# A streaming encoder layer on eight cores: an opening ring of eleven buffers, three tiles loaded earlier, four squares on GpSimd

## The chip, the cores and the metric

The kernel runs on the eight cores of one Trainium2 chip, as one launch. The cores work on their own rows and exchange nothing. The metric is the device time of the slowest core in microseconds, the median of three runs. Engines are named TensorE (PE; its weight loads PEld), VectorE (DVE), ScalarE (ACT), GpSimd (POOL) and SyncE (SP), which issues most of the DMAs.

## The reference

One layer of a trunk. Each row of `x` (2048 prompt rows, and 8 streams of 16 new rows) goes through an adaLN modulation and RMS norm, one projection into pooling columns, queries, keys, values and forget logits, causal attention with a forget bias, a pooling mixer, an output projection, and then a squared-ReLU MLP. The part that the change touches is the start:

```
mod = jax.nn.silu(c) @ w_mod + b_mod
sh1, sc1, g1, sh2, sc2, g2 = jnp.split(mod, 6, axis=-1)
h = modulate(rms_norm(x), sh1, sc1)      # rms_norm needs mean(x * x) of every row
proj = h @ w_in                          # u, q, k, v and the forget logits
logf = jax.nn.log_sigmoid(f_logit + b_f)
```

Every core needs the forget logits and the inverse norms of all 2048 rows, since the forget bias is a cumulative sum over the whole sequence; it makes queries for two own tiles of 128 rows and one stream, and keys and values for all tiles that its queries see.

## The kernel before, in words

The work has two stages: mixing (norm, projections, attention, output projection) and channel mixing (the MLP). Float32 operands are split for TensorE into a high part (ScalarE copies with rounding) and a low part (VectorE subtracts), and each product is made of three: high by high, high by low, low by high.

The mixing stage has an opening, written out by hand for each engine (`opening_loads`, `opening_act`, `opening_dve`, `opening_pe`, `opening_pool`), and then a loop of steps (`range(STEPS)`) that streams tiles of keys and values. The order on each engine is the order of the code; semaphores hold it to the other engines.

**The ring of the opening.** `LOADS` is a list of 38 loads of 512 KB: eight chunks `sc` of the modulation's scale columns, pieces 0 to 3 of the weights `wq` of pooling inputs and queries, eight chunks `sh` of the shift columns, pieces 4 to 7 of `wq`, and the tiles `x` 2 to 15. Load n goes into buffer n modulo `RING`, and `load_first` (L447) lets SyncE wait until load n - RING has been used: a chunk by its product with the conditioning vectors (`mod_used`), a piece by VectorE's split (`w_ready`), a tile by the sums of its group of four (`f_summed`). With `RING = 8` piece 4 follows `sh` 0, and tile 12 follows tile 4. The eight buffers lie in the regions `values` and `early`, 32 KB of each partition.

**TensorE's order in the opening** (`opening_pe`, L902): the scale chunks; the projection of the two own tiles on the first 512 columns, `project(0, 0)` and `project(0, 1)`, 24 products of 512 columns each (L921); the shift chunks (L105); `project(1, 0)`, two turns of the modulation rows (L911), `project(1, 1)`, with the pieces 4 to 7; then `sums(0)`, the projections of 66 extra rows, `sums(1)`, `sums(2)`, `sums(3)`. A `sums(q)` takes four tiles: 64 small products with the forget weights (L944), then 64 products of the squared tiles with a constant (L950), for which all four squares of the group must be there. The squares (`square`, L569) are ScalarE's; the four buffers `sq` are reused by every group, so those of group q wait for the sums of group q - 1.

**What stands around the last group.** SyncE issues tiles 4 to 11 in `opening_loads`; then the first four weight loads of the stream (`FIRST[0:4]`), the extra rows, two more weight loads, tiles 12 to 15, `FIRST[6:]` and thirteen small loads, and then goes into the loop, where the stream tiles come first (L1389). ScalarE makes the squares of tiles 12 to 15 as the last thing of its opening, behind the first splits of the stream's weights (L1504) and two query norms. VectorE meanwhile makes low parts of these weights (L1623), evicts the projections from PSUM (L798 to L803) and computes the query norms (L700 to L719); in step 0 it splits the first stream tile (L1627) and reads the sums of all tiles (L818), and in step 1 it evicts the first streamed tile of 66 rows (L1693). GpSimd, after its last opening DMA, scales the stream tiles (L1438), one step's tiles at a time. In step 1 it first sends rows of that eviction to memory, so the next tiles' scaling stands behind it.

Of the kernel before, what the change touches and what calls it, by code (L numbers as in the profile page):

```python
# [7 lines left out]
ALU = mybir.AluOpType  # L8
# [4 lines left out]
P = 128  # L13
D = 1024
KT = D // P
SEQ = 2048
SLOTS = SEQ // P
# [140 lines left out]
KIB = 1024  # L158
# [95 lines left out]

    return sum(2 if BLOCKS[n // HG][0] == 0 else 1 for n in range(u))

RING = 8
PIECES_W = 8
LOADS = ([("sc", k) for k in range(KT)] + [("wq", p) for p in range(4)] + [("sh", k) for k in range(KT)]
         + [("wq", p) for p in range(4, PIECES_W)] + [("x", s) for s in range(2, SLOTS)])  # L260
# [20 lines left out]
def mixing(nc, t, keep, O, sems):  # L281


    at = Places(nc.sbuf_base)
    R_RAW = 6
    UR = 2
    with ExitStack() as ctx:
        bank = [ctx.enter_context(nc.psum_tensor(f"bank{i}", [P, W], F32)) for i in range(8)]

        tiles = Shelf(nc, "q_", at.weights, 64 * KIB)  # L290
        w_hi0, w_lo0 = tiles.put("w_hi", [P, KT, 2 * W], F32R), tiles.put("w_lo", [P, KT, 2 * W], F32R)
        tiles = Shelf(nc, "q_", at.weights + 16 * KIB, 8 * KIB)
        xn, bias0 = tiles.put("xn", [EXT, D]), tiles.put("bias", [P, 2 * W])
        tiles = Shelf(nc, "q_", at.weights + 40 * KIB, 8 * KIB)
        bias_e0, qsq = tiles.put("bias_e", [XROWS, 2 * W]), tiles.put("qsq", [P, ATT])
        tiles = Shelf(nc, "q_", at.weights + 56 * KIB, 8 * KIB)
        y0, rst, f, fa = (tiles.put(n, [P, W]) for n in ("y0", "rst", "f", "fa"))
# [4 lines left out]
        sq = lambda j: (sq23 if j >= 2 else sq01)[:, j % 2]  # L302
        tiles = Shelf(nc, "q_", at.raw, 12 * KIB)
        x_own = [tiles.put(f"x_own{i}", [P, KT, P]) for i in range(2)]
        x_ext, wf = tiles.put("x_ext", [P, KT, EXT]), tiles.put("wf", [P, KT, FCOLS])
        tiles = Shelf(nc, "q_", at.values, 32 * KIB)
        raw0 = [tiles.put(f"raw{i}", [P, KT, P]) for i in range(RING)]
        v0 = Shelf(nc, "q_", at.early + 9 * KIB, 2 * KIB).put("v", [P, W])
        tiles = Shelf(nc, "q_", at.bias + 2 * KIB, 4 * KIB)
        wf1 = tiles.put("wf1", [P, KT, FCOLS])  # L310
# [2 lines left out]
        tiles = Shelf(nc, "q_", at.late, 10 * KIB)  # L313
# [3 lines left out]
        tiles = Shelf(nc, "q_", at.late + 10 * KIB, 5 * KIB)  # L317
# [119 lines left out]
        def loaded(engine, what, i):  # L437

            n = LOADS.index((what, i))
            engine.wait_ge(raw0_in[n % RING], 16 * (n // RING + 1))  # L440
# [24 lines left out]
        def opening_loads(sp):  # L465
            sp.dma_start(cond[:], t["cT"]).then_inc(Q["c_in"], 16)
            for k in range(KT):
                load_first(sp, "sc", k)
                if k == 0:
                    sp.dma_start(keep.ident[:], t["ident"]).then_inc(Q["setup_in"], 16)  # L470
                    sp.dma_start(keep.bmT[:], t["b_modT"]).then_inc(Q["setup_in"], 16)
                    sp.dma_start(wf[:], t["w_f"]).then_inc(Q["setup_in"], 16)
                if k == 5:
                    for i in range(2):
                        sp.dma_start(x_own[i][:], t["xt"][i]).then_inc(own_in[i], 16)
            for what, i in LOADS[KT:LOADS.index(("x", 2))]:
                load_first(sp, what, i)
            sp.dma_start(x_ext[:], t["xt_ext"]).then_inc(Q["x_ext_in"], 16)
            load_first(sp, "x", 2)
            load_first(sp, "x", 3)  # L480
            for to, src in ((qg[:], t["q_gain"].broadcast_to([P, HD])), (gain[:], t["k_gain"].broadcast_to([P, HD])),
                            (picks[:], t["picks"]), (bf4[:], t["b_f4"]), (tri, t["tri"])):
                sp.dma_start(to, src).then_inc(Q["consts_in"], 16)
            for s in range(4, 12):
                load_first(sp, "x", s)

        def opening_loads_late(sp):
# [48 lines left out]
        def opening_pool(pool):  # L536
            wide = keep.part(1, 0).unsqueeze(2).broadcast_to([P, KT, P])
            pool.wait_ge(Q["scaled"], 1)
            for i in range(2):
                for half in range(2):  # L540
                    k = slice(4 * half, 4 * half + 4)
                    pool.wait_ge(Q["x_squared"], i + 1)
                    pool.tensor_tensor(x_own[i][:, k, :], x_own[i][:, k, :], wide[:, k, :], ALU.mult).then_inc(Q["x_scaled"], 1)
            pool.wait_ge(Q["biased"], 4)
            pool.wait_ge(Q["x_ext_in"], 16)
            scale_extra(pool, x_ext, keep).then_inc(Q["ge_scaled"], 1)
            for c in range(2):
                cols = slice(c * W, (c + 1) * W)
                pool.wait_ge(Q["e_out"], c + 1)
                pool.dma_start(t["shift"][:, cols], ext0[SHIFT_P:EXT, cols]).then_inc(shift_out0, 16)  # L550
            pool.wait_ge(Q["x_bank_out"], 2)
            pool.dma_start(t["shift_f"], ext_f[SHIFT_S:SHIFT_S + 1, :]).then_inc(shift_out0, 16)
            for c in range(2):
                cols = slice(c * W, (c + 1) * W)
                pool.wait_ge(shift_out0, 48)
                pool.dma_start(bias_e0[0:HALO_A, cols], t["shift"][1:2, cols].broadcast_to([HALO_A, W])).then_inc(bias0_in, 16)
                pool.dma_start(bias_e0[HALO_A:XROWS, cols], t["shift"][0:1, cols].broadcast_to([XROWS - HALO_A, W])).then_inc(bias0_in, 16)
            pool.dma_start(bias_f[:], t["shift_f"].broadcast_to([NEW, FCOLS])).then_inc(bias0_in, 16)

        logs = [0]  # L560

# [7 lines left out]
        def square(act, s):  # L569
            src = x_own[s] if s < 2 else buffer("x", s)  # L570
            if s < 2:
                act.wait_ge(own_in[s], 16)
            else:
                loaded(act, "x", s)
            if s >= 4:
                act.wait_ge(Q["f_summed"], s // 4)
            act.activation(sq(s % 4), src[:], ACT.Square).then_inc(Q["x_squared"], 1)
# [6 lines left out]
        def opening_act(act, split_first):  # L584
            def split_w(p):
                loaded(act, "wq", p)
                k, c = of_piece(p)
                act.activation(w_hi0[:, k, c], piece_raw(p), ACT.Copy).then_inc(Q["w_hi_ready"], 1)

            def mod_rows():  # L590
                for j in range(2):
                    act.activation(rows0[32 * j:32 * j + 2, :], ps_x[32 * j:32 * j + 2, 0:2 * P], ACT.Copy).then_inc(Q["rows_out"], 1)

            act.preload_act_table_set(TABLE_SET)
            act.wait_ge(Q["c_in"], 16)
            act.activation(e[:], cond[:], ACT.Exp, scale=-1.0).then_inc(Q["silu"], 1)
            square(act, 0)
            square(act, 1)
            act.wait_ge(Q["mod_used"], KT)
            act.wait_ge(Q["rows_zero"], 1)  # L600
            mod_rows()
            for i in range(2):
                for half in range(2):
                    act.wait_ge(Q["x_scaled"], 2 * i + half + 1)
                    k = slice(4 * half, 4 * half + 4)
                    act.activation(g_hi[:, i, k, :], x_own[i][:, k, :], ACT.Copy).then_inc(Q["g_hi_ready"], 1)
                split_w(2 * i)
                split_w(2 * i + 1)
            for p in range(4, PIECES_W):
                split_w(p)  # L610
            act.wait_ge(Q["mod_used"], 2 * KT)
            act.wait_ge(Q["turned"], 1)
            mod_rows()
            square(act, 2)
            square(act, 3)
            act.wait_ge(Q["ge_scaled"], 1)
            act.activation(ge_hi[:], x_ext[:], ACT.Copy).then_inc(Q["ge_hi_ready"], 1)
            act.wait_ge(Q["squares_in"], 1)
            root(act, ya[:], va[:], 1.0, 0.0, Q["rooted"])
            for s in range(4, 8):  # L620
                square(act, s)
            for c, b in enumerate((ps_x, ps_e)):
                act.wait_ge(Q["bias_spread"], c + 1)
                act.activation(bias0[:, c * W:(c + 1) * W], b[:], ACT.Copy).then_inc(Q["bias_copied"], 1)
            for s in range(8, 12):
                square(act, s)
            split_first(0, 4)
            act.wait_ge(Q["xn_in"], 16)
            act.activation(xn[:], xn[:], ACT.Square, accum_out=ve[:]).then_inc(Q["row_squared"], 1)
            act.wait_ge(Q["row_squared"], 1)  # L630
            root(act, ye[:], ve[:], 1.0 / D, keep.eps[0:EXT], Q["rooted"])
            for n in range(2):
                act.wait_ge(Q["uq_ready"], n + 1)
                if n:
                    act.wait_ge(Q["q_reduced"], n)
                act.activation(qsq[:], q_rows[n], ACT.Square).then_inc(Q["q_squared"], 1)
                split_first(4 + 2 * n, 6 + 2 * n)
                if n:
                    act.wait_ge(Q["q_normed"], n)
                norm_root(act, n)  # L640
            for s in range(12, SLOTS):
                square(act, s)

        def late_act(act, i):
            if i == 0:
# [722 lines left out]
        def _(sp):  # L1368
# [39 lines left out]
            sp.wait_ge(Q["cols_summed"], 2)  # L1408
            for item in FIRST[4:6]:
                load(item)  # L1410
            for s in range(12, SLOTS):
                load_first(sp, "x", s)
            for item in FIRST[6:]:
                load(item)
            opening_loads_late(sp)
# [797 lines left out]
```

## Time and profile before

| | before |
|---|---|
| median of 3 runs (range) | 923.11 us (917.86 to 923.37) |
| profiled execution, its time | 919.85 us |
| its span, slowest core | 918.1 us |
| busy share PE, DVE, ACT, POOL | 87%, 59%, 45%, 9% |
| spans of the eight cores | 898.0 to 918.1 us |

The span runs from the first to the last instruction of the slowest core; the time of the execution has the launch around it. The shares are means over the whole span, in which the opening, the streamed attention and the MLP have different limits. The chain of waits on the page goes back through the MLP's products on TensorE (L2068 and L2055) and stops where the second stage begins, so it shows nothing of the opening; that has to be read from the timeline and from the idle times of TensorE.

### The profile page before, as it was taken

The numbers are of one execution on the slowest core, as the hardware profiler recorded it, in microseconds if no ns is written. First come the engines' busy times: TensorE is split into PE (matmuls) and PEld (weight loads), VectorE is DVE, ScalarE is ACT, GpSimd is POOL, SyncE is SP. The second block draws the span as 40 slices with busy tenths as digits, with TensorE's granted clock in tenths as the row PEclk, the third lists the DMA queues.
The fourth block names the chain that finished last, engine by engine and source line by source line (L and its number), as shares of the span: only waits on it lengthen the run. The fifth ranks groups of instructions, "written<-read, shape, count | busy, mean of one in ns | idle before, by whom it ended". The sixth has DMA issues, their size and how long they took to land. (4 is left out here: it accounts for less than half of the span.)

```text
span 918.1 us, 15406 instructions; the slowest of 8 cores (898.0 to 918.1 us)
## 1 busy us (share of the span) xinstructions
PE 795.4 (87%) x5705; PEld 669.0 (73%) x5705; DVE 540.2 (59%) x1292; ACT 411.3 (45%) x914; POOL 86.2 (9%) x120
## 2 busy tenths in 40 slices
PE   2579666899997999899969999996587799999998
PEld 0357554568676877677747787885587799999998
DVE  0421458727567765666636765678784766664443
ACT  1332533515445654454525554663522555543331
POOL 0200122203150001100002000000005100000000
PEclk9989877879997999999989999999569799999999
DMA  8864823454343455676978857675810355545553
GB/s 251 262 215 170 221 79 128 114 148 133 95 120 92 132 160 162 169 199 175 233 185 203 237 140 232 170 210 131 247 49 1 106 174 180 197 141 174 176 177 104
DMA packets 69967, 149.02 MB, mean 162 GB/s; under 512 B 9878, under 2 KB 23879, under 8 KB 67717
## 3 DMA queue, kind: packets, MB, share of 16 engines
q1 hardware_dynamic: 48693, 116.09, 41.3%
q10 hardware_dynamic: 19792, 29.80, 13.9%
q0 software_dynamic: 1408, 2.15, 0.7%
q8 instruction: 46, 0.75, 0.3%
q14 instruction: 28, 0.23, 0.1%
HBM read 137.00 MB, written 11.00 MB: 161 GB/s over the span
## 5 line engine op out<-in xcount | busy, mean ns | idle before, releaser
L1800 PE MATMUL bank<-t_w_hi,t_x_hi 128*128 128x512 f32 x384 | 163.3, 425 | 0.0
L1800 PE MATMUL bank<-t_w_lo,t_x_hi 128*128 128x512 f32 x384 | 153.3, 399 | 0.0
L1800 PE MATMUL bank<-t_w_hi,t_x_lo 128*128 128x512 f32 x384 | 153.3, 399 | 0.0
L1800 PEld LDWEIGHTS bank<-t_w_hi,t_x_hi 128*128 128x128 f32 x384 | 74.6, 194 | 25.5 <-issue 7.1
L1800 PEld LDWEIGHTS bank<-t_w_hi,t_x_lo 128*128 128x128 f32 x384 | 74.1, 193 | 17.2
L1800 PEld LDWEIGHTS bank<-t_w_lo,t_x_hi 128*128 128x128 f32 x384 | 74.4, 194 | 13.4 <-issue 0.5
L1623 DVE TENSOR_TENSOR t_w_lo<-t_raw,t_w_hi 128x512 fp32r<-128x512 f32 x72 | 48.8, 693 | 48.9 <-ACT t_w_hi L1504 48.8
L2068 PE MATMUL c_ps_d<-c_a_lo,c_dn_hi 128*128 128x272 f32 x256 | 74.3, 290 | 0.0
L2068 PE MATMUL c_ps_d<-c_a_hi,c_dn_lo 128*128 128x272 f32 x256 | 73.8, 288 | 0.0
L2068 PE MATMUL c_ps_d<-c_a_hi,c_dn_hi 128*128 128x272 f32 x256 | 73.7, 288 | 0.0
L2018 DVE TENSOR_TENSOR c_dn_lo<-c_dn_raw,c_dn_hi 128x1024 fp32r<-128x1024 f32 x32 | 39.2, 1225 | 43.7 <-ACT c_dn_hi L1977 43.7
L1597 ACT ACTIVATE t_probs<-t_probs,least 128x128 f32<-128x128 f32 (+2 forms) x84 | 46.1, 551 | 34.3 <-DVE least L1728 32.8
L1580 ACT ACTIVATE t_ksplit<-t_kvn 128x256 fp32r<-128x256 f32 x48 | 20.0, 417 | 92.2 <-DVE t_kvn L1712 92.2
L1847 PE MATMUL bank<-t_v,t_pT 128*128 128x128 f32 x408 | 59.9, 295 | 0.9 <-DVE O L1748 0.9
L1977 ACT ACTIVATE c_dn_hi<-c_dn_raw 128x1024 fp32r<-128x1024 f32 x32 | 33.9, 1059 | 55.8 <-PE c_ps_d L2068 55.8
L1858 PE MATMUL bank<-ident_r,t_ksplit 128*128 128x128 f32 x192 | 23.8, 249 | 38.2 <-DVE t_ksplit L1714 38.2
L1858 PEld LDWEIGHTS bank<-ident_r,t_ksplit 128*128 128x128 f32 x192 | 21.4, 144 | 48.3 <-DVE t_ksplit L1714 44.0
L1847 PEld LDWEIGHTS bank<-t_v,t_pT 128*128 128x128 f32 x408 | 54.6, 208 | 1.1 <-DVE t_pT L1733 1.0
L1557 ACT ACTIVATE t_kT<-bank 128x512 fp32r<-128x512 f32 x48 | 28.5, 594 | 55.6 <-PE bank L1858 30.5
L1438 POOL TENSOR_TENSOR t_raw<-t_raw,modT 128x512 f32<-128x512 f32 x32 | 33.8, 1074 | 181.7 <-DMA t_raw<-in_xt 181.6
L1687 DVE SCALAR_TENSOR_TENSOR t_kvn<-bank,rstd,t_bias 128x512 f32<-128x512 f32 x48 | 35.8, 746 | 23.2 <-PE bank L1800 19.0
L2068 PEld LDWEIGHTS c_ps_d<-c_a_hi,c_dn_hi 128*128 128x128 f32 x256 | 48.3, 189 | 0.0
(359 smaller groups left out, 1890.6 us busy)
## 6 DMA issues: line engine op xcount, KB each, us to landing
t_raw<-in_w_kv SPq DMA_DIRECT2D x72, 256.0 KB, 4.2
t_raw<-in_w_mod SPq DMA_DIRECT2D x64, 256.0 KB, 4.9
up_raw<-in_w_up SPq DMA_DIRECT2D x16, 1024.0 KB, 5.3
c_dn_raw<-in_w_down SPq DMA_DIRECT2D x32, 512.0 KB, 4.3
t_brow<-brow ACTq DMA_DIRECT2D x46, 256.0 KB, 6.1
q_raw<-in_w_mod SPq DMA_DIRECT2D x16, 512.0 KB, 10.8
t_raw<-in_xt SPq DMA_DIRECT2D x32, 256.0 KB, 4.9
q_raw<-in_xt SPq DMA_DIRECT2D x14, 512.0 KB, 10.6
```

The lines of the kernel that those rows point to most:

```text
L1438: pool.tensor_tensor(x, x, wide[:, 4 * item[2]:4 * item[2] + 4, :], ALU.mult).then_inc(S["scaled"], 1)
L1557: act.activation(kT[b % 2][:, :, s * P:(s + 1) * P], ps_kt, ACT.Copy).then_inc(S["kT_ready"], 1)
L1580: act.activation(ksplit[:, :, 0, :], by_head(kvn[n % 2][:, 0:GW]), ACT.Copy).then_inc(S["k_hi_ready"], 1)
L1597: act.activation(p, p, ACT.Exp, scale=-1.0, bias=least[:, piece, HG * g + h:HG * g + h + 1], accum_out=total[:, piece, HG * g + h:HG * g + ...
L1623: dve.tensor_tensor(w_at(w_lo, item), raw_of(item)[:], w_at(w_hi, item).bitcast(F32), ALU.subtract).then_inc(S["split_ready"], 1)
L1687: dve.scalar_tensor_tensor(kvn[n % 2][:], ps_kv[(i - 1) % 2][:], keep.rstd[:, 4 * q + s:4 * q + s + 1], bias[:, g, :], ALU.mult, ALU.add). ...
L1800: last = pe.matmul(ps_kv[i % 2][0:m, :], a, c[:, at, :], start=(k == 0 and j == 0), stop=(k == KT - 1 and j == 2))
L1847: last = pe.matmul(ps_o[:, n * P:(n + 1) * P], pT[u % 2][:, part, cols], v[(HG * b + s) % V_RING][:, h, :], start=(s == first and part == ...
L1858: last = pe.transpose(ps_kt[:, h, :], ksplit[:, h].rearrange("p a d -> p (a d)"), keep.ident_r[:])
L1977: act.activation(dn_hi[s % DB][:], dn_raw[s % DB][:], ACT.Copy).then_inc(S["dn_hi_ready"], 1)
L2018: dve.tensor_tensor(dn_lo[s % DB][:], dn_raw[s % DB][:], dn_hi[s % DB][:].bitcast(F32), ALU.subtract).then_inc(S["dn_ready"], 1)
L2068: last = pe.matmul(ps_d[d % 3][:, 0:ROWS], w[s % DB][:, i, :], x[:, f, :], start=(f == 0 and j == 0), stop=(f == FT - 1 and j == 2))
```

## The change

The opening ring gets eleven buffers instead of eight; the three new ones lie in the region `stream`, which is otherwise used by the streams' attention much later. By the rule of `load_first` all waits of the ring then look eleven loads back. Tiles 12 to 14 are issued right behind tile 11; tile 15 stays where the four were. The squares of tiles 12 to 15 are taken out of ScalarE's opening and made by GpSimd as products of the tile with itself, at the end of its opening, each behind the landing of its tile and behind the sums of the third group.

```diff
-RING = 8
+RING = 11
@@ mixing
-        raw0 = [tiles.put(f"raw{i}", [P, KT, P]) for i in range(RING)]
+        raw0 = [tiles.put(f"raw{i}", [P, KT, P]) for i in range(8)]
+        tiles = Shelf(nc, "q_", at.stream, 12 * KIB)
+        raw0 += [tiles.put(f"raw{i}", [P, KT, P]) for i in range(8, RING)]
@@ opening_loads
-            for s in range(4, 12):
+            for s in range(4, 15):
                 load_first(sp, "x", s)
@@ opening_pool
             pool.dma_start(bias_f[:], t["shift_f"].broadcast_to([NEW, FCOLS])).then_inc(bias0_in, 16)
+            for s in range(12, SLOTS):
+                loaded(pool, "x", s)
+                pool.wait_ge(Q["f_summed"], 3)
+                pool.tensor_tensor(sq(s % 4), buffer("x", s)[:], buffer("x", s)[:], ALU.mult).then_inc(Q["x_squared"], 1)
@@ opening_act
-            for s in range(12, SLOTS):
-                square(act, s)
@@ sync
             for item in FIRST[4:6]:
                 load(item)
-            for s in range(12, SLOTS):
-                load_first(sp, "x", s)
+            load_first(sp, "x", 15)
             for item in FIRST[6:]:
                 load(item)
```

## Rows read from the trace of the kernel before

**Rows 1.** Spans of the cores: us from first to last instruction, mean granted clock.
```profile
core 6: 918.1 us, clock 0.924
core 7: 898.4 us, clock 0.941
```
**Rows 2.** Stretches of core 6: length, each engine's busy us (instructions), PE clock, DMA share, GB/s.
```profile
50.00:125.00 75.00, 54.12 (x752) 41.01 (x743) 28.07 (x56) 30.25 (x45) 7.60 (x13) 0.80 0.68 206
...
500.00:640.00 140.00, 131.21 (x1024) 106.62 (x1024) 98.78 (x306) 74.59 (x206) 4.46 (x4) 0.99 0.69 189
```
**Rows 3.** Timeline of SyncE's DMA issues: start, us, operation, count.
```profile
50.06 2.62 SPq L461 DMA_DIRECT2D q_raw<-in_w_qu  x4
...
97.42 2.85 SPq L463 DMA_DIRECT2D q_raw<-in_xt  x4
```
**Rows 4.** Timeline of TensorE, 49 to 74 us: start, us, operation, count, idle before and its releaser.
```profile
49.39 3.63 PE L105 MATMUL bank<-q_raw,cT 128*2 128x256 f32 x64
...
59.48 0.80 PE L921 MATMUL bank<-q_w_hi,q_g_hi 128*128 128x512 f32 x1 [6.45 <-DVE q_w_lo L733]
...
68.01 0.39 PE L921 MATMUL bank<-q_w_lo,q_g_hi 128*128 128x512 f32 x1
...
73.04 0.39 PE L921 MATMUL bank<-q_w_hi,q_g_lo 128*128 128x512 f32 x1
```
**Rows 5.** Stretch of core 6 behind that idle time, columns as in rows 2.
```profile
60.00:64.00 4.00, 4.00 (x11) 3.06 (x10) 3.62 (x5) 2.89 (x5) 0.00 (x0) 0.50 0.86 322
```
**Rows 6.** Timeline of ScalarE and VectorE, core 6, around the weight pieces 4 to 7.
```profile
57.11 1.06 ACT L588 ACTIVATE q_w_hi<-q_raw 128x1024 fp32r<-128x1024 f32 x1 [19.74 <-DMA q_raw<-in_w_qu]
...
62.34 1.23 DVE L733 TENSOR_TENSOR q_w_lo<-q_raw,q_w_hi 128x1024 fp32r<-128x1024 f32 x1 [0.36 <-ACT q_w_hi L588]
...
64.05 0.88 DVE L728 COPY O<-bank 2x256 f32<-2x256 f32 x2
```
**Rows 7.** Timeline of TensorE on core 7, the same place.
```profile
53.32 0.50 PE L921 MATMUL bank<-q_w_hi,q_g_hi 128*128 128x512 f32 x1 [3.30 <-DVE q_w_lo L733]
```
**Rows 8.** Timeline of TensorE on core 6, the third and fourth group of sums.
```profile
102.97 3.31 PE L950 MATMUL bank<-q_sq,mean 128*32 128x128 f32 x64 [2.67 <-ACT q_sq L577]
110.39 3.64 PE L944 MATMUL bank<-q_raw,q_wf 128*32 128x128 f32 x64 [4.11 <-DMA q_raw<-in_xt]
121.68 3.64 PE L950 MATMUL bank<-q_sq,mean 128*32 128x128 f32 x64 [7.65 <-ACT q_sq L577]
```
**Rows 9.** Timeline of ScalarE and VectorE, core 6, 106 to 132 us.
```profile
117.66 3.88 ACT L577 ACTIVATE q_sq<-q_raw 128x1024 f32<-128x1024 f32 x4
...
106.22 1.29 DVE L1623 TENSOR_TENSOR t_w_lo<-t_raw,t_w_hi 128x512 fp32r<-128x512 f32 x2
107.42 1.41 DVE L803 SCALAR_TENSOR_TENSOR O<-bank,rstd,q_bias 128x512 f32<-128x512 f32 x2
...
109.70 1.29 DVE L1623 TENSOR_TENSOR t_w_lo<-t_raw,t_w_hi 128x512 fp32r<-128x512 f32 x2 [0.18 <-ACT t_w_hi L1504]
...
125.38 0.69 DVE L818 TENSOR_SCALAR q_v<-bank 128x512 f32<-128x512 f32 x1 [2.59 <-PE bank L950]
...
131.52 0.69 DVE L1693 COPY t_ext<-bank 66x512 f32<-66x512 f32 x1 [4.85 <-PE bank L1800]
```
**Rows 10.** GpSimd's groups by form: shapes, count, busy us, mean ns, idle before.
```profile
L1337 POOL TENSOR_TENSOR up_lo<-up_raw,up_hi 128x2048 fp32r<-128x2048 f32 x1 | 4.6, 4599 | 180.5 <-ACT up_hi L1309 180.5
```
**Rows 11.** Timeline of GpSimd and VectorE where both run.
```profile
117.64 2.04 POOL L1438 TENSOR_TENSOR t_raw<-t_raw,modT 128x512 f32<-128x512 f32 x2 [16.26 <-DMA t_raw<-in_xt]
...
133.04 4.05 POOL L1438 TENSOR_TENSOR t_raw<-t_raw,modT 128x512 f32<-128x512 f32 x4
...
117.78 0.92 DVE L700 TENSOR_TENSOR aq<-rq 128x12 f32<-128x12 f32 x1 [0.47 <-ACT rq L567]
...
119.74 0.17 DVE L704 SCALAR_TENSOR_TENSOR rq<-aq,rq 128x12 f32<-128x12 f32 x1
...
134.80 2.85 DVE L1627 TENSOR_TENSOR t_x_lo<-t_raw,t_x_hi 128x512 fp32r<-128x512 f32 x1 [2.60 <-ACT t_x_hi L1522]
```

## The prediction

> **What bounds the kernel now.** I read the cores first. Core 6 sets the time: 918.1 us, where core 7 takes 898.4 [rows 1]; the run that was profiled took 919.85, so 1.75 us lie around the span. Then the table by stages, to see where TensorE is not full. From 500 to 640 us it is busy 131.21 of 140 at a granted clock of 0.99; from 50 to 125 us it is busy 54.12 of 75 at 0.80 [rows 2]. The opening is where time can be had, and since the steady stages are full of products whose loads wait for buffers that products free, a start that comes x us earlier should end x us earlier. The cores exchange nothing, so this holds for each core by itself.
>
> So I looked for what ends TensorE's idle times in the opening. There are four long ones: 6.45 us until 59.48, behind VectorE's split of a weight piece [rows 4]; then 2.67, 4.11 and 7.65 us until 102.97, 110.39 and 121.68, behind squares, a tile's landing, and squares again [rows 8]. The change names the last two. The first has the same ring behind it.
>
> **The ring, a change in the opening's first third.** With eight buffers the weight pieces 4 to 7 wait for the buffers of the shift chunks 0 to 3, so SyncE issues all four at 50.06, when the first shift product has run [rows 3]. The shift products end at 49.39 + 3.63 = 53.02; the next projection starts at 59.48 and ends at 73.43 [rows 4]. With eleven buffers the pieces 4, 5, 6 wait for the pieces 1, 2, 3 to be split, and only piece 7 waits for shift chunk 0. Piece 3 is read by the last six products of the first tile, which lie 24 products before 49.39. At the full clock 22 steps take 73.04 - 68.01 = 5.03 us, 0.229 each [rows 4], so that is before 43.9. Pieces 4 to 6 are then issued by 44, and have 9 us to land and be split before 53.02: hidden.
>
> Piece 7 is issued at about 50.06, where piece 4 was. Piece 4 had landed at 57.11, 7.05 us later, and needed 1.06 us of ScalarE and 1.23 of VectorE [rows 6]: ready at 59.4. TensorE reads it after 18 products, 53.05 + 18 x 0.229 = 57.2, and so waits 2.2 us, does six more (60.8), waits until the rows of the modulation are copied (0.88 after the split and two small instructions: about 61.0 [rows 6]), and needs 0.45 for the turns and 24 x 0.229 = 5.5: end at 66.9. Part of this is the clock: behind the idle 6.45 us the granted clock stood at 0.50, the 1.2 GHz level, from 60 to 64 [rows 5], and with a wait of 2 us I expect 2.4 GHz to stay, as on core 7, where after 3.30 us the first product took 0.50 against 0.80 here [rows 4, 7]. **Gain: 73.4 - 66.9 = 6.5 us.** Upper end: piece 7 lands as early as core 7's piece 4, no stall, 64.6, gain 8.8. Lower end: it is ready no earlier than the fourth piece is now, 62.34 + 1.23 = 63.6 [rows 6], gain 2.4. I take 6.5, since piece 7 goes out into the same empty queue as piece 4 did.
>
> What follows is TensorE's own sequence up to 102.97, so it moves along. The first tiles, x_ext and the constants are issued right behind piece 7 instead of behind four pieces, and come no later. More loads stand in the queue while the scale chunks still arrive; they stand behind them, and I charge nothing, with the rival below if that is wrong.
>
> **Tiles 12 to 14 earlier.** Three DMA issues, of about 0.7 us each (four took 2.85), leave the place at 97.42 [rows 3] and stand ahead of the first four weight loads of the stream, which move back some 2 us; their first reader is ScalarE's split behind the squares of tiles 8 to 11, for which TensorE still waits until 102.97 [rows 8], long after these loads go out behind the first group's sums. Tile 15 stays. The 4.11 us go; but they are worth nothing by themselves, since TensorE then waits for the squares.
>
> **The squares.** ScalarE loses four squares, 3.88 us from 117.66, and their wait [rows 9]; behind them nothing is late, since VectorE's next splits need VectorE itself. GpSimd gets them. All times from here are on the old clock, before the 6.5 are taken off. They start when the sums of tiles 8 to 11 are done, 102.97 + 3.31 = 106.3 [rows 8]. No row has a GpSimd product of 1024 columns. From below: half of the 4.05 us for four of 512 columns with one operand repeated, 2.03 each [rows 11]; from above, half of the 4.60 us for 2048 columns with two full operands [rows 10], 2.3 each. I take 2.3 as the likelier shape: 9.2 us, done at 115.5, or about 117 if VectorE gets in between. Then 3.64 for the 64 products: 119.2 to 120.8 where it was 125.32 [rows 8], so **TensorE is 4.5 to 6.1 us ahead here**. Behind the squares on GpSimd's queue stand the scalings of the first stream tiles, which started at 117.64, held by their landing [rows 11]; they are hardly later.
>
> **But VectorE then takes it back.** While GpSimd multiplies, VectorE's instructions with two inputs in SBUF stand still: a split that starts at 134.80, inside four GpSimd products from 133.04 to 137.09, took 2.85 us; a product of 12 columns inside two others, from 117.64, took 0.92, where a like one outside took 0.17 [rows 11]. In the 9 us of the squares VectorE works on its own chain: splits from 106.22, evictions from PSUM at 107.42 (1.41, not held), small steps, splits from 109.70, then the q norms. If one VectorE instruction gets through behind each square, the split of 109.70 starts at about 117.2: 7.5 us late. If it gets none, as in the case at 134.80, 118.9: 9.2 late. VectorE has only 2.59 + 4.85 = 7.44 us of idle in the stretch up to its eviction of the first tile at 131.52, and both idles are waits for TensorE [rows 9], which the change shortens. So the eviction, from which the next 20 us hang, comes at 131.5 + 7.5 - 7.4, unmoved; at 133.3 if nothing gets through; and if the lock cost nothing, TensorE decides: 119.2 + 6.2 for the first tile, 125.6, a gain of 5.9. **I take 0, with the ends -1.8 and +5.9**, because both held instructions of the rows are of this kind.
>
> The Trainium skill, SBUF — State Buffer, "Who interferes with whom", says that a VectorE instruction with two SBUF inputs and a GpSimd instruction that reads SBUF exclude each other, the first to start holding the port for that whole instruction. By it VectorE would get in after the square that is running, the 7.5; the row at 134.80 passed two boundaries of GpSimd without getting in, and by it the sum would be 1.8 us worse.
>
> **Sum:** 6.5 + 0 = 6.5 us: core 6 at 911.6, the run at 913.3 against its 919.85. That run lies 3.3 us under the median of 923.11; the four executions are 917.86, 919.85, 923.11 and 923.37, their middle 921.5, and I take 921.5 - 6.5 = **915**.
>
> **Rivals.**
> 1. *VectorE is held far less* (it gets in at the gaps, or its instructions fall beside the squares): 6.5 + 5.9 = 12.4, **909**. For it: 0.92 at 117.78 is a short wait. Against: 134.80. Chance 0.18.
> 2. *Piece 7 comes early*, no stall: gain 8.8, **912.7**. For it: core 7 resumes after 3.30 us [rows 7]; against: it is a fast core, not the one that sets the time. Chance 0.12.
> 3. *The opening does not gain*: three more loads of 0.5 MB in flight delay the last scale chunk. At the 206 GB/s of the stretch from 50 us, 1.5 MB are 7.3 us, all that the ring gives [rows 2]. Against it: they are issued behind that chunk, on one queue. Time **921**. Chance 0.13.
> 4. *Slower*: the squares themselves. VectorE's 7.4 us of idle and the 6.5 of the opening cover 13.9 us; if one square takes over 3.5 us, the end is later than before. At 5 us each VectorE would be 20 us late: 921.5 + 6.1 = **928**; above 6 us each it is over 1%. For it: the products at the start were stretched by VectorE's; against: 2.3 from the nearest row. Chance 0.07.
>
> **The numbers.** The forecast has the rest, 0.50, its own range 911 to 919 (the bounds of piece 7, and some 3 us of spread between runs). One per cent of 923.11 is 9.2 us, about what a measurement of this kernel can tell from no change, so faster means under 913.9. Of the forecast's 0.50, 0.15 lies there; of the first two rivals 0.17 and 0.08: faster 0.40. Slower by over 1% is 0.05 of the fourth. The rest, 0.55, is the same. The range 907 to 921 leaves out the fourth rival and the outer parts of the first and the third.
>
> **What would show it.** Ring: three of the four splits of pieces 4 to 7 done before the shift products end, and the idle time of 6.45 us shrunk to about 2. Tiles: no wait for a landing before the last column sums. Squares: four GpSimd products of about 2.3 us right after the third group's sums, TensorE's last 64 products some 5 us nearer to them, VectorE's splits there lengthened to 2 us or more, and its wait for the first tile gone. Wrong it would be if VectorE still waits for TensorE at that eviction (rival 1), if the first projection starts later than now (rival 3), or if the gain of the opening is visible at 100 us and not at 700.

## The result, and the profile after

The changed kernel takes 909.45 us, median of four executions (907.32 to 910.33), where the kernel before took 920.50 beside it (917.86 to 923.37): a ratio of 0.9876, with a 95% interval of 0.9832 to 0.9920. Measured again later, beside other runs of before, it was 0.9892 (0.9853 to 0.9931). So it is faster by 9 to 11 us, about one per cent; the forecast of 915 stood 5.5 us too high, 1.0 of it in the base (921.5 taken, 920.5 measured) and the rest in the gain (6.5 forecast, 11 measured here). In what follows medians are over all executions of a kernel, while ratios and intervals leave out those in which the cores of a die ran at a lower clock and the time was longer.

The cores, span and mean granted clock, against core 6's 918.1 before [rows 1]:

```profile
core 0: 907.0 us, clock 0.936
...
core 4: 907.7 us, clock 0.932
...
core 6: 907.5 us, clock 0.932
core 7: 895.9 us, clock 0.941
```

Three cores now end within 0.7 us of each other, where one stood alone. I keep core 6, since the rows of before are from it. Its stretches (length, busy us of TensorE, weight loads, VectorE, ScalarE and GpSimd, granted clock, DMA share, GB/s):

```profile
50.00:125.00 75.00, 62.62 (x813) 45.75 (x812) 35.68 (x60) 29.01 (x45) 20.40 (x22) 0.91 0.62 190
60.00:64.00 4.00, 3.70 (x17) 3.05 (x18) 1.81 (x7) 2.23 (x3) 1.36 (x3) 1.00 0.33 108
```

TensorE is busy 62.62 of these 75 us instead of 54.12 [rows 2], and from 60 to 64 us its clock is 1.00 instead of 0.50 [rows 5].

**The first place.** Timelines of core 6 around the weight pieces 4 to 7, of SyncE, ScalarE and TensorE (start, us, operation, count, and in brackets the idle time before and its releaser):

```profile
39.38 13.43 SPq L463 DMA_DIRECT2D q_raw<-in_w_qu  x4
...
50.44 1.06 ACT L594 ACTIVATE q_w_hi<-q_raw 128x1024 fp32r<-128x1024 f32 x1 [10.71 <-DMA q_raw<-in_w_qu]
...
57.92 1.06 ACT L594 ACTIVATE q_w_hi<-q_raw 128x1024 fp32r<-128x1024 f32 x1 [3.99 <-DMA q_raw<-in_w_qu]
...
52.67 2.77 PE L105 MATMUL bank<-q_raw,cT 128*2 128x256 f32 x48
55.37 0.50 PE L925 MATMUL bank<-q_w_hi,q_g_hi 128*128 128x512 f32 x1
...
60.30 0.50 PE L925 MATMUL bank<-q_w_hi,q_g_hi 128*128 128x512 f32 x1 [0.54 <-DVE q_w_lo L737]
```

Pieces 4, 5 and 6 are split from 50.44 on, before the shift products end at 52.67 + 2.77 = 55.44. The second projection starts at once, with no idle time, where it stood 6.45 us [rows 4]. For piece 7, the last of the four issues that end at 52.81, it waits 0.54.

**The second place.** Timelines of core 6 behind the third group's sums, of TensorE, GpSimd and VectorE (the lines of 99.59 and 104.19 are the second and the fourth square by themselves):

```profile
95.61 1.95 PE L954 MATMUL bank<-q_sq,mean 128*32 128x128 f32 x64 [2.67 <-ACT q_sq L583]
97.35 1.96 PE L948 MATMUL bank<-q_raw,q_wf 128*32 128x128 f32 x64
106.22 3.64 PE L954 MATMUL bank<-q_sq,mean 128*32 128x128 f32 x64 [6.91 <-POOL q_sq L564]
...
97.74 8.34 POOL L564 TENSOR_TENSOR q_sq<-q_raw 128x1024 f32<-128x1024 f32 x4 [3.15 <-PE bank L954]
99.59 2.33 POOL L564 TENSOR_TENSOR q_sq<-q_raw 128x1024 f32<-128x1024 f32 x1
...
104.19 1.89 POOL L564 TENSOR_TENSOR q_sq<-q_raw 128x1024 f32<-128x1024 f32 x1
...
121.12 4.04 POOL L1441 TENSOR_TENSOR t_raw<-t_raw,modT 128x512 f32<-128x512 f32 x4
...
98.87 3.60 DVE L1626 TENSOR_TENSOR t_w_lo<-t_raw,t_w_hi 128x512 fp32r<-128x512 f32 x2
102.39 1.40 DVE L807 SCALAR_TENSOR_TENSOR O<-bank,rstd,q_bias 128x512 f32<-128x512 f32 x2
104.27 1.82 DVE L706 SCALAR_TENSOR_TENSOR ve<-ve,ae 66x1 f32<-66x1 f32 x1
106.31 1.29 DVE L1626 TENSOR_TENSOR t_w_lo<-t_raw,t_w_hi 128x512 fp32r<-128x512 f32 x2
...
119.60 0.68 DVE L1696 COPY t_ext<-bank 66x512 f32<-66x512 f32 x1
122.88 2.85 DVE L1630 TENSOR_TENSOR t_x_lo<-t_raw,t_x_hi 128x512 fp32r<-128x512 f32 x1 [2.59 <-ACT t_x_hi L1525]
```

The landing wait of 4.11 us [rows 8] is gone: the products L948 follow the sums directly. The four squares take 8.34 us, and TensorE waits 6.91 for them. VectorE is held: two splits take 3.60 where they took 1.29 [rows 9], a small step 1.82 where it takes 0.16. But at 119.60 it evicts the first tile with no wait, where it had waited 4.85 us for TensorE [rows 9].

To compare kernels I take distances inside a core, and their mean over the eight cores: **first distance**, from the end of the shift products to the end of the second projection; **second distance**, from the end of the third group's sums to VectorE's eviction of the first streamed tile; **rest**, from that eviction to the end. In us, with the core extremes of the two distances:

| kernel | first | second | rest |
|---|---|---|---|
| before | 17.9 (14.8 to 20.4) | 25.4 (25.2 to 26.5) | 779.3 |
| after | 12.0 (11.3 to 13.0) | 22.0 (21.1 to 22.9) | 782.6 |
| after, again | 11.8 (11.3 to 13.1) | 21.7 (21.1 to 22.7) | 781.4 |
| ring only | 12.0 (11.3 to 13.2) | 25.8 (25.2 to 26.4) | 779.7 |
| squares only | 17.6 (14.9 to 19.9) | 22.0 (21.2 to 22.8) | 780.1 |
| pieces held | 18.2 (16.0 to 20.4) | 22.0 (21.3 to 22.8) | 781.8 |
| late loads | 11.9 (11.3 to 13.1) | 22.4 (21.2 to 25.7) | 780.1 |
| squares on ScalarE, early | 11.9 (11.3 to 12.9) | 17.7 (16.2 to 18.9) | 781.4 |
| the same, idle products on GpSimd | 11.7 (11.3 to 13.0) | 22.1 (21.6 to 22.3) | 780.0 |
| squares on ScalarE, early, late loads | 11.6 (11.3 to 12.4) | 17.4 (16.4 to 18.8) | 780.9 |

### The profile page after: what moved, and what is told of

It is laid out like the page before. It is cut to its first block and busy times, and to the rows that moved or that the text cites. A ratio compares the mean times of both kernels' runs of the same rounds, so it can differ in the third digit from the quotient of the medians.

```text
span 907.7 us, 15406 instructions; the slowest of 8 cores (894.2 to 907.7 us)
## 1 busy us (share of the span) xinstructions
PE 789.6 (87%) x5705; PEld 664.0 (73%) x5705; DVE 545.1 (60%) x1292; ACT 407.3 (45%) x910; POOL 96.0 (11%) x124
## 5 line engine op out<-in xcount | busy, mean ns | idle before, releaser
L1861 PEld LDWEIGHTS bank<-ident_r,t_ksplit 128*128 128x128 f32 x192 | 21.6, 144 | 48.0 <-DVE t_ksplit L1717 43.5
L2071 PEld LDWEIGHTS c_ps_d<-c_a_lo,c_dn_hi 128*128 128x128 f32 x256 | 48.3, 188 | 0.0
```

The costliest lines, as they stand in the source:

```text
L1861: last = pe.transpose(ps_kt[:, h, :], ksplit[:, h].rearrange("p a d -> p (a d)"), keep.ident_r[:])
L2071: last = pe.matmul(ps_d[d % 3][:, 0:ROWS], w[s % DB][:, i, :], x[:, f, :], start=(f == 0 and j == 0), stop=(f == FT - 1 and j == 2))
```

## The experiments

My theory after the result: two gains that add, 5.9 us of the ring in the first distance and 3.4 of the squares in the second. The rivals: that one of the two makes it all; that the ring gains by something else than the earlier pieces; that the early tiles carry a part; and, for the second distance, that VectorE's lock costs nothing.

**Ring alone** (squares back on ScalarE in their late place):

```diff
@@ opening of GpSimd
-            for s in range(12, SLOTS):
-                ...
@@ end of opening_act
+            for s in range(12, SLOTS):
+                square(act, s)
```

> Eleven buffers and tiles 12 to 14 early, but the four squares back on ScalarE in their old place. Two distances are read on every core: from the end of the shift products to the end of the second projection (14.8 to 20.4 us before, 11.3 to 13.0 after the change), and from the end of the third group's sums to VectorE's eviction of the first streamed tile (25.2 to 26.4 before, 21.0 to 22.9 after). Theory (two separate gains, the ring's and the squares'): first distance 11 to 13, second 25 to 26, no better than before although the tiles have landed; time about 6 us under the kernel before, 914. Rival (the early tiles make the second gain, not the squares): second distance 21 to 23, time as the changed kernel, 909. Rival (the squares make it all): first distance 15 to 20, time 920.

Measured: 911.67 us, ratio 0.9939 (0.9909 to 0.9969), some 5.6 us. The first distance is the changed kernel's, the second is that of before. TensorE waits 14.18 us for the late squares (core 6's timeline):

```profile
61.31 0.50 PE L923 MATMUL bank<-q_w_hi,q_g_hi 128*128 128x512 f32 x1 [1.27 <-DVE q_w_lo L735]
...
117.73 3.64 PE L952 MATMUL bank<-q_sq,mean 128*32 128x128 f32 x64 [14.18 <-ACT q_sq L579]
```

So the tiles that come early only turn a wait for a landing into a longer wait for squares.

**Squares alone** (a ring of eight, the tiles 12 to 15 in their old place):

```diff
-RING = 11
+RING = 8
...
```

> Eight buffers and the loads of tiles 12 to 15 in their old place; only the squares are moved to GpSimd. Theory: first distance as before, 15 to 20 us; second distance 21 to 23 us as after the change, because the late tiles land before GpSimd comes to them; time 3 to 4 us under the kernel before, 917. Rival (the early tiles are needed for the second gain): second distance 24 to 26, time 920. Rival (the lock takes all that the squares give): second distance 25 to 27, time 920 or more.

Measured: 914.85 us, 0.9962 (0.9934 to 0.9990), some 3.5 us, of which the interval allows 1 to 6. Now the first distance is that of before and the second the changed kernel's 22.0, though core 6's TensorE still waits 1.75 us for a late tile. The two gains, 5.6 and 3.5, add to 9.1, about what the whole change gives.

**Pieces held** (all of the change, but pieces 4 to 7 are issued no earlier than with eight buffers):

```diff
             elif what == "wq":
+                if i >= 4:
+                    sp.wait_ge(Q["mod_used"], KT + i - 3)
```

> The changed kernel, but the issue of the weight pieces 4 to 7 is held until the shift chunks 0 to 3 have been used, as the ring of eight held it. Theory (the first gain is these pieces): first distance, from the end of the shift products to the end of the second projection, 16 to 20 us as before the change (12.0 after it, mean of the cores), second distance 22 us as after; time 5 to 6 us above the changed kernel, as with the squares alone (about 915). Rival (the first gain comes from the shift chunks or tiles that the ring lets in earlier): first distance stays at 11 to 13, time 909.

Measured: 915.10 us, 0.9955 (0.9929 to 0.9981). Core 6's TensorE has the old idle time, and behind it the old 1.2 GHz level (granted clock 0.50 from 58 to 62 us), with 0.63 us for a product that takes 0.39 in the changed kernel:

```profile
58.27 0.79 PE L927 MATMUL bank<-q_w_hi,q_g_hi 128*128 128x512 f32 x1 [6.49 <-DVE q_w_lo L739]
58.86 0.63 PE L927 MATMUL bank<-q_w_lo,q_g_hi 128*128 128x512 f32 x1
```

The first distance goes back to 18.2: the issue time of these four loads is all of the ring's gain. The loads behind them on SyncE's queue are held too, but none of those is read inside the first distance.

**Late loads** (tiles 12 to 14 issued where they were, the rest of the change kept):

```diff
-            for s in range(4, 15):
+            for s in range(4, 12):
                 load_first(sp, "x", s)
...
```

> The changed kernel with tiles 12 to 14 loaded in their old place, beside tile 15. Theory (the early tiles are worth nothing, since GpSimd comes to each late tile after it has landed): both distances as after the change, 12.0 and 22.0 us, time the same within half a per cent. Rival (they are worth the 4 us that TensorE waited for a landing): second distance 24 to 26, time 3 to 4 us above the changed kernel.

Measured: 907.77 us, 0.9882 (0.9850 to 0.9913), the changed kernel's 0.9892 of the same set of runs. So no gain of the early tiles is seen in the time. On seven cores the second distance is 21.2 to 22.8 us; on core 5 it is 25.7, but not because GpSimd waited for a tile. Core 5's GpSimd and VectorE:

```profile
96.03 7.44 POOL L564 TENSOR_TENSOR q_sq<-q_raw 128x1024 f32<-128x1024 f32 x4
...
96.39 8.24 DVE L1627 TENSOR_TENSOR t_w_lo<-t_raw,t_w_hi 128x512 fp32r<-128x512 f32 x2
```

The squares ran without a gap, and the first of the two splits stood 7.64 us, until behind the fourth square. This is the prediction's case "if it gets none", on one core of the 48 in the six runs with products of 128x1024 on GpSimd; whether the late loads brought it about is open.

**Squares on ScalarE, early** (no GpSimd: tiles 12 and 13 ahead of the q norms, 14 and 15 between them):

```diff
...
@@ opening_act
+            for s in (12, 13):
+                square(act, s)
             for n in range(2):
                 ...
                 split_first(4 + 2 * n, 6 + 2 * n)
+                if n == 0:
+                    for s in (14, 15):
+                        square(act, s)
```

> The changed kernel with the squares taken back from GpSimd to ScalarE, but earlier: two behind the norm of the extra rows, two behind the first pair of weight splits of the query norms, where ScalarE stood idle; GpSimd does none, so VectorE is not held. Theory (the port that GpSimd and VectorE share cost 4 to 6 us of VectorE's chain, which sets the eviction): second distance 17.5 to 19.5 us against 22.0 after the change, VectorE's splits there at 1.3 us for two, time 2 to 4 us under the changed kernel, about 906. Rival (VectorE's chain is set by ScalarE's work, not by the port): four squares of 1 us in ScalarE's order delay the query norms, second distance 22 to 24, time 909 to 911.

Measured: 905.65 us, 0.9840 (0.9811 to 0.9870), the lowest ratio of all. Core 6's VectorE and ScalarE:

```profile
97.13 1.28 DVE L1627 TENSOR_TENSOR t_w_lo<-t_raw,t_w_hi 128x512 fp32r<-128x512 f32 x2
98.33 1.40 DVE L808 SCALAR_TENSOR_TENSOR O<-bank,rstd,q_bias 128x512 f32<-128x512 f32 x2
100.08 0.16 DVE L707 SCALAR_TENSOR_TENSOR ve<-ve,ae 66x1 f32<-66x1 f32 x1
...
97.32 1.99 ACT L579 ACTIVATE q_sq<-q_raw 128x1024 f32<-128x1024 f32 x2
...
100.98 1.99 ACT L579 ACTIVATE q_sq<-q_raw 128x1024 f32<-128x1024 f32 x2
```

The same VectorE instructions take 1.28 and 0.16, not 3.60 and 1.82, and ScalarE has room for its 3.98 us of squares. The second distance is 17.7.

**The same, with idle products on GpSimd** at the time and of the size of the squares; nobody reads what they write:

```diff
+            for s in range(4):
+                pool.wait_ge(Q["f_summed"], 3)
+                ...
+                pool.tensor_tensor(buffer("x", 8 + 2 * (s % 2))[:], buffer("x", 9)[:], buffer("x", 9)[:], ALU.mult).then_inc(Q["pool_idle"], 1)
```

> As the run with the early squares on ScalarE, and GpSimd makes four idle products of 128x1024 (tile 9 by itself, into buffers that nobody reads any more) in the place of its squares. Nothing waits for them, so they cost only what they hold. Theory: VectorE's two-input instructions beside them lengthen by 4 to 6 us in sum, second distance 21.5 to 24, all of it against the run without them; time 3 to 5 us above that run. Rival (no lock, the long VectorE instructions of the changed kernel come from something else): no difference to the run without them.

Measured: 909.09 us, 0.9890 (0.9857 to 0.9922). Core 6's GpSimd and VectorE:

```profile
90.77 8.34 POOL L565 TENSOR_TENSOR q_raw<-q_raw 128x1024 f32<-128x1024 f32 x4 [4.29 <-PE bank L960]
...
91.96 3.54 DVE L1632 TENSOR_TENSOR t_w_lo<-t_raw,t_w_hi 128x512 fp32r<-128x512 f32 x2
97.30 1.81 DVE L712 SCALAR_TENSOR_TENSOR ve<-ve,ae 66x1 f32<-66x1 f32 x1
```

The holds are back, and so is the distance: 22.1, on every core 21.6 or more, where without these products no core is above 18.9. GpSimd's products cost VectorE 4.4 us, with nothing waiting for their results. In the time it is 4.6 us by the ratios (0.9890 against 0.9840); their intervals just overlap, the distances do not.

**Early squares, late loads**, and **the changed kernel again** beside it:

> The run with the early squares on ScalarE, with tiles 12 to 14 loaded in their old place. The late tiles landed 3.2 us before to 4.0 us after the end of the third sums in the kernel before; ScalarE comes to tiles 12 and 13 right at that end and to 14 and 15 about 4 us behind it. Theory (a load is worth only what its reader waits): second distance 17.7 to 19, at most 1 us worse than with early tiles. Rival (early squares need early tiles): second distance 20 or more, time at least 2 us above that run.

> The changed kernel once more, beside these runs on one chip, so that they are compared with it and not only with the kernel before: ratio to the kernel before 0.985 to 0.992; distances 12.0 and 22.0 us in the mean of the cores.

Measured: 906.72 us, 0.9877 (0.9836 to 0.9917), and 910.06, 0.9892. The second distances are 17.4 and 21.7. On core 6 of the former TensorE waits for a tile again, but not to its loss:

```profile
99.18 3.64 PE L949 MATMUL bank<-q_raw,q_wf 128*32 128x128 f32 x64 [3.99 <-DMA q_raw<-in_xt]
```

The early squares save 4.3 us in the second distance with the early loads, and 5.0 with the late ones. In the time their two runs stand at 0.9840 and 0.9877, the two of the changed kernel at 0.9876 and 0.9892, so they are 0 to 5 us ahead, with intervals that overlap: that they shorten the opening is shown by the distances; that the whole kernel is faster by them is at most made probable.

## Why the prediction was right or wrong

**The ring: right in its mechanism, its size from too special a core.** Pieces 4 to 6 were hidden and the clock stayed at 2.4 GHz, as forecast, though with less room: they were issued from 39.38 to 42.86 and reached ScalarE 10 to 11 us later, and the last of them was split at 55.20, just before the shift products ended. Two numbers missed. Piece 7 was to be 7.05 us on its way and to stall TensorE for 2.2; it was issued at 52.48, ScalarE took it at 57.92, 5.4 us later, and the stall was 0.54. So core 6 gained 20.4 - 12.2 = 8.2 us in the first distance, near my upper end of 8.8. But core 6 had the worst opening of the eight in that execution (with the squares alone, where the ring is the old one, it had the shortest, 14.9): the mean core gained 5.9, and the ring alone gave 5.6 in the time. The 6.5 lies between by luck of two errors. What I should have seen is that core 7's idle time of 3.30 [rows 7] bounded what a change could save there, while the run ends with whichever core is slowest then.

**Three more loads in flight: nothing**, as charged. The shift products, which wait for the last chunks, end at 51.7 us in the mean of the seven runs with the early pieces, and at 51.5 in the three runs with the pieces issued as before. Rival 3 is out.

**Tiles 12 to 14: worth nothing** in the time, as argued; the run with late loads and the squares on GpSimd shows it, and so does the one with the early squares.

**The squares on GpSimd: the step that failed is the sum of VectorE's loss**, +7.5 late against 7.44 of idle, put at 0. It measured a gain of 3.4 us (mean of the second distance 25.4 to 22.0, and 3.5 in the time of the squares alone). On core 6, where the distance went from 25.2 to 22.0, each term counted from the end of the third group's sums:
- Late at the fourth pair of splits: forecast 7.5. Before, they started 109.70 - 106.28 = 3.42 behind the sums [rows 8, 9]; after, 106.31 - 97.56 = 8.75. That is 5.3. The forecast had squares of 2.3 us and some 1.5 us for VectorE's turns between them. The squares took 2.09 us in the mean, turns included: 1.89 for the first and the last, 2.33 for the two that stood behind a split, so VectorE's turns cost them 0.9 in all. They were over after 8.5 us, and the splits went right behind them. Only three instructions stood long for them; evictions from PSUM ran beside, 1.40 us for two as before.
- Idle given back: 7.4, as forecast; what is left of VectorE's idle is below 0.5 us.
- From there to the eviction VectorE needed 119.60 - 106.31 = 13.3 us, where before it was 131.52 - 109.70 - 7.44 = 14.4: another 1.1, which I had not in the sum. Some 0.6 of it are short waits for ScalarE that went, 0.3 fewer holds by the scalings.

So 5.3 - 7.4 - 1.1 = -3.2, where the sum had 0. TensorE itself came nearer by 6.9 us (third sums to fourth sums, 19.1 to 12.2 in the mean; forecast 4.5 to 6.1), and VectorE gave 3.5 of it back. The lock is real: it takes 4.4 us by the run with idle products, more than half of the 7.5 that I charged. The second distance is 17.7 where GpSimd does no squares; that the changed kernel would come to the same without the lock is an inference from that run. (The forecast's own figure for no lock, 119.2 + 6.2, adds up to 125.4, not 125.6.)

Whether VectorE gets in behind each square was left open between 7.5 and 9.2. On core 6 it does: read one by one, the two splits from 98.87 on took 1.31 and 2.38 us and ended at 100.17 and 102.47, each 0.55 behind the end of a square (99.62 and 101.92), and the step at 104.27 ended with the last square, at 106.08. On cores 0, 1, 4 and 7 the splits were already running when the squares began, and there the first square was the longer one, 2.56 to 2.82. The Trainium skill, SBUF — State Buffer, "Who interferes with whom", has it that whichever of the two engines issues first holds the shared ports for its whole instruction, and that the other is blocked; on these cores the trace agrees, in both directions. By that alone I would have a waiting split get in behind the running product, and twice it did not: on core 5 of the run with late loads, where it passed three boundaries of the squares, and at 122.88, where it passed two boundaries of the four scalings from 121.12 and ended at 125.73, 0.57 behind the last, as the one of before did [rows 11]. Why these cases differ was not tried; the length of the products does not decide it, since squares of 1.89 us are on both sides.

**The rivals.** Rival 1 named 909, and the time came out there, but by another way: its sign, VectorE still waiting for TensorE at that eviction, is not in the trace, and VectorE was held. Rival 2, an early piece 7, came true on core 6 with 1.7 us of its 2.3. Rival 4 needed squares above 3.5 us.

**From the opening to the end.** The rest is 779.3 us before and 779.7 to 782.6 in the others: what was won at 120 us was kept to the end but for 0.4 to 3.3 us, less than the rest differs between the cores of one run. The eviction itself came at 126.9 us before, in the mean, and at 117.5 and 116.8 in the two runs of after: 9.4 and 10.1 us earlier, where the medians differ by 11.05 and 8.96. That these are not equal pair by pair is the spread of the runs.

## What to carry to other kernels

Where one engine's idle time is to pay for another engine's new work, count which instructions are really held and for how long: here a charge of 7.5 us was 5.3, because the products were shorter and VectorE's turns between them cost less, and that was two thirds of what turned no gain into 3.4 us. A gain in an opening is to be read on all cores; the slowest core shows the largest gain, and afterwards another core is the slowest. And before work goes to an engine that shares a port with the one on the critical path, look for a gap in a third: ScalarE had room for the same squares, two of them 1.5 us and two 5.2 us behind the third sums, where before it made them 11.4 behind, and VectorE lost next to nothing by it.

## What the runs showed of the hardware

A GpSimd product of a 128x1024 tile with itself took 1.88 to 1.91 us where no split of VectorE got in ahead of it, and 2.09 to 2.95 where one did; four in a row took 7.44 to 8.50 over all runs and cores. The nearer row was my lower bound of 2.03, from products of 512 columns with an operand repeated (four in 4.05). The Trainium skill, GPSIMD Engine Reference, "3.1 Elementwise — side-by-side cycle accounting", has some 2.6 cycles an element for a product of two tensors; at the 1.2 GHz that the page's section 1, "Specifications", names, 1024 elements would be 2.2 us, an estimate. The trace has 1.89, and the measurement decides.

The same instruction of VectorE got in behind GpSimd's squares of 1.89 us and passed two boundaries of products of 1.01 us, 24 us apart in one trace; on one core of another run it passed three boundaries of the squares as well. And the cores differ by more than the change moves: in the changed kernel the rest is between 777.2 us (core 5) and 788.2 (core 0).
